# Hybrid decoder layer on eight cores: first w_in block between the pieces of x, shared sample cache rows, sample recurrence in six steps, looser attention banks

**Trace summary.** One profiled execution on the slowest core, in us unless ns is written; L12 is line 12 of the kernel. 1 busy time (PEld: TensorE's weight loads), 2 busy tenths in 40 slices (PEclk: granted clock), 3 DMA queues, 4 the chain that ended last, 5 costly groups with the idle time before them and its releaser, 6 DMA issues.

```text
span 2439.5 us, 42937 instructions; the slowest of 8 cores (2419.2 to 2439.5 us)
## 1 busy us (share of the span) xinstructions
PE 2249.0 (92%) x16384; PEld 1547.8 (63%) x16384; DVE 807.5 (33%) x1372; ACT 599.4 (25%) x1165; POOL 366.9 (15%) x501
## 2 busy tenths in 40 slices
PE   2999999999999998886688799999999999999997
PEld 0776566676677675563566466666666666666666
DVE  1122243533344313333233312333332324232336
ACT  2222053333222124445244212101101010101014
POOL 0000111221122002122344553000000000000000
PEclk8999999999999998896788799999999999999999
DMA  8577487999799752313552283633525151625303
GB/s 208 136 196 183 106 182 158 170 188 187 149 181 185 145 100 53 70 36 104 133 128 61 57 185 78 130 70 70 93 46 105 35 104 36 124 46 108 64 24 141
DMA packets 115419, 279.07 MB, mean 114 GB/s; under 512 B 12266, under 2 KB 61546, under 8 KB 104196
## 3 DMA queue, kind: packets, MB, share of 16 engines
q0 software_dynamic: 36800, 161.76, 38.1%
q1 hardware_dynamic: 78420, 114.57, 16.3%
HBM read 403.66 MB, written 34.38 MB: 180 GB/s over the span
## 4 chain that ended last, share of the span: by engine, by line
PE 82%; DMA 8%; issue 3%; ACT 2%; DVE 2%; SPq 2%; POOL 1%; DVEq 0%; ACTq 0%; POOLq 0%
PE ps L833 19%; PE ps L857 18%; PE ps L538 16%; PE ps L526 14%; PE ps L800 4%; PE ps L731 2%; DMA wblk_n<-wflat 2%; PE ps L749 2%; DMA v_own<-kout_k 2%; PE ps L600 1%; DMA k_own<-kout_k 1%; PE ps L762 1%; DMA sbias_c<-sbias 1%; DMA xres_o<-xT 1%; DMA xc_n<-xT 1%
## 5 line engine op out<-in xcount | busy, mean ns | idle before, releaser
L538 PE MATMUL ps<-wblk_n,hb_n 128*128 128x256 bf16 (+1 forms) x4288 | 489.9, 274 | 14.1 <-ACT kout_k L945 10.6
L538 PEld LDWEIGHTS ps<-wblk_n,hb_n 128*128 128x128 bf16 (+1 forms) x4288 | 415.5, 98 | 78.6 <-issue 20.8
L857 PE MATMUL ps<-HT_m,wd_m 128*128 128x348 bf16 (+3 forms) x3072 | 453.9, 310 | 0.3 <-ACT HT_m L1180 0.3
L833 PE MATMUL ps<-hb_n,wu_m 128*128 128x348 bf16 (+1 forms) x3072 | 452.7, 310 | 0.0
L526 PE MATMUL ps<-hb_n,wblk_n 128*128 128x512 bf16 (+4 forms) x2192 | 413.3, 349 | 0.0
L857 PEld LDWEIGHTS ps<-HT_m,wd_m 128*128 128x128 bf16 x3072 | 300.1, 98 | 151.6 <-issue 1.0
L833 PEld LDWEIGHTS ps<-hb_n,wu_m 128*128 128x128 bf16 x3072 | 300.2, 98 | 151.3 <-issue 0.2
L526 PEld LDWEIGHTS ps<-hb_n,wblk_n 128*128 128x128 bf16 (+1 forms) x2192 | 215.1, 99 | 187.4 <-issue 14.8
L1180 ACT ACTIVATE HT_m<-rl_m 128x348 bf16<-128x348 f32 (+1 forms) x192 | 94.4, 492 | 751.4 <-DVE rl_m L1517 751.4
L1537 DVE TENSOR_TENSOR x1T_o<-x1T_o,ps 128x348 f32<-128x348 f32 (+3 forms) x384 | 196.0, 515 | 238.2 <-PE ps L857 238.2
L1517 DVE SCALAR_TENSOR_TENSOR rl_m<-ps,rB_n 128x348 f32<-128x348 f32 (+1 forms) x192 | 99.7, 519 | 354.2 <-PE ps L833 354.2
(11 more groups left out here) (203 smaller groups left out, 1731.2 us busy)
## 6 DMA issues: line engine op xcount, KB each, us to landing
wblk_n<-wflat POOLq DMA_DIRECT2D x52, 1024.0 KB, 12.2
xc_n<-xT SPq DMA_DIRECT2D x80, 512.0 KB, 10.6
wu_m<-wu_flat POOLq DMA_DIRECT2D x16, 2048.0 KB, 12.9
wd_m<-w_down POOLq DMA_DIRECT2D x16, 2048.0 KB, 24.2
Kt_s<-ck POOLq DMA_DIRECT2D x32, 256.0 KB, 13.8
Vt_s<-cv POOLq DMA_DIRECT2D x32, 256.0 KB, 12.4
xres_o<-xT SPq DMA_DIRECT2D x16, 512.0 KB, 6.6
y_own<-ytok_f SPq DMA_DIRECT2D x8, 1024.0 KB, 3.9
```

What stands on the lines that cost most here:

```text
L538: ins = e.o.matmul(ps[0:m, 0:ncols], lhsT=hb[n % 2][:, kc, t0:t0 + m], rhs=wv[:, kc, 0:ncols], start=kc == 0, stop=kc == 15)
L833: ins = e.o.matmul(ps[:, 0:n], lhsT=ub[:, kc, fc * 128:(fc + 1) * 128], rhs=hT[:, kc, c0:c0 + n], start=kc == 0, stop=kc == 15)
L857: ins = e.o.matmul(ps[:, 0:n], lhsT=wd[g % 2][:, fc, dc * 128:(dc + 1) * 128], rhs=HT[g % 2][:, fc, c0:c0 + n], start=f8 == 0, stop=f8 == 7)
```

**Timings so far.**

| | us |
|---|---|
| time, median of 3 runs | 2439.15 (2438.8 to 2439.51) |
| profiled execution's own time | 2440.98 |
| its span, slowest core (core 1) | 2439.5 |
| spans of the other cores | 2419.2 to 2437.6 |
| TensorE busy | 2249.0 |
| VectorE, ScalarE, GpSimd busy | 807.5, 599.4, 366.9 |

**Reference program.**

```python
h = rmsnorm(x, attn_norm_w); proj = h @ w_in          # w_in: 2048 x 6160
gq, gk, gv, gg, glr, aq, ak, av = split(proj)         # 512 512 1024 1024 16 1024 1024 1024
# gated linear attention, 4 heads: S_t = diag(a_t) S_{t-1} + k_t^T v_t ; o_t = q_t S_t
log_a = log_sigmoid(glr @ w_gk_up + b_gk) / 16
# attention, 8 heads of 128: each query reads 129 keys at distance 1, 4 and 16, ALiBi bias,
# the three results combined by a softmax over their log-sum-exps
# sample tokens do both against their own state and their cache of 2048 keys and values
x = x + concat(rmsnorm(gla) * silu(gg), rmsnorm(att)) @ w_out
y = rmsnorm(x + square(relu(rmsnorm(x) @ w_up)) @ w_down)   # w_up: 2048 x 8192
# outputs: y, the new keys and values, the final states
```

**Change tried.** Seven edits, all together.

1. SP's start: each engine waits for the constant it needs (`d_nw`, `d_ones`) and for the others (`d_consts`) where they are first used. POOL issues only the first weight block at the start, the second after piece 9 of x and the third after piece 13. `pe_first` does the 9 x 16 products of the first block piece by piece behind the squares' products, two token tiles a bank, in banks 0 to 4; "ov 0 0" does nothing more on TensorE.
2. `kout` is three buffers of three tiles each, sent out with one DMA each (the last with two).
3. Dilation 1: the four tokens of a sequence share `Kt[0]` and `Vt[0]`; tokens 1 to 3 replace one row each, and the bias table `sbias` has a column set for each token.
4. "samp" is six steps spread between a tenth and eight tenths of a head's recurrence; the four transposes share a bank and one eviction, the four state products share two banks. For the last head "pre" stands right after the last gate product.
5. `pe_values` takes the second half's banks at unit 2, not 0.
6. VectorE adds a head's sums of squares after unit 9, not 10.
7. `pe_wout` does the first half (8 products) of five output tiles ahead of the second halves, not of three.

```diff
...
-        steps += rec + ([("pre",)] if h == 3 else []) + [("samp", h), ("norm", h)]
+        rec = spread(rec, [("samp", h, k) for k in range(6)], 0.1, 0.8)
+        if h == 3:
+            rec.insert(rec.index(fill[-1]) + 1, ("pre",))
+        steps += rec + [("norm", h)]
...
-    sbias = A0.alloc("sbias", [128, 24], F32)
+    sbias = A0.alloc("sbias", [128, 48], F32)
...
-    skhT = A2.alloc("skhT", [16, 128], BF16, 4)
+    skhT = A2.alloc("skhT", [16, 512], BF16)
...
-    kout = Arena(nc, A2s.off, "k").alloc("kout", [128, 256], F32, 3)
+    kout = Arena(nc, A2s.off, "k").alloc("kout", [128, 3, 256], F32, 3)
...
+    def pe_first(e, kc):
+
+        if kc == 0:
+            for b in range(5):
+                PS.take(e, ("first", b), S["kout"].at(0, 0, min(2 * b + 1, 8)))
+                for ti in range(2 * b, min(2 * b + 2, 9)):
+                    PS.of[("okv", 0, 0, ti)] = PS.of[("first", b)]
+        wv = wblk[0][:, 0:4096].rearrange("p (kc n) -> p kc n", kc=16)
+        e.wait_ge(*S["d_w0"].at(0))
+        pe_hT(e, 0, kc)
+        for ti in range(9):
+            m, last = 128 if ti < 8 else 16, ti % 2 == 1 or ti == 8
+            ins = e.o.matmul(PS.f32("okv", 0, 0, ti)[0:m, ti % 2 * 256:ti % 2 * 256 + 256], lhsT=hb[0][:, kc, ti * 128:ti * 128 + m], rhs=wv[:, kc, :],
+                             start=kc == 0 and ti % 2 == 0, stop=kc == 15 and last)
+            if kc == 15 and last:
+                ins.then_inc(*S["full"].hit("okv", 0, 0, ti))
+                if ti % 2:
+                    S["full"].also("okv", 0, 0, ti - 1)
+        S["full"].also("load", 0)
...
+                if n == 0:
+                    pe_first(e, st[2] - 1)
...
+            if n == 0:
+                pe_first(e, 15)
...
+                if which or c:
+                    pe_tm(e, 0, ("okv", which, c), 256, ti * 128, 128 if ti < 8 else 16, ("okv", which, c, ti), S["kout"].at(which, c, ti))
...
+        if k == 0:
+            ps = PS.take(e, ("sZ", h), S["sga"].at("se1", h))
+            e.wait_ge(*S["glr"].at(3, 2))
+            e.o.matmul(ps[0:16, 0:128], lhsT=glrT[0:17, 1024:1040], rhs=wgk[0:17, h * 128:(h + 1) * 128], start=True, stop=True).then_inc(*S["full"].hit("sZ", h))
...
+        elif k == 1:
+            ps = PS.take(e, ("sB", h), S["sga"].at("seB", h))
+            e.wait_ge(*S["sga"].at("slan", h))
+            e.o.matmul(ps[:, 0:16], lhsT=slan[:], rhs=Ub[:], start=True, stop=True).then_inc(*S["full"].hit("sB", h))
...
+        elif k == 4:
+            PS.take(e, ("sT", h), S["sga"].at("skhT", h))
             e.wait_ge(*S["sgp"].at("khat", h, 3))
-            e.o.transpose(PS.bf("sT", h, j)[0:16, 0:128], khat4[:, j, :], identb[:]).then_inc(*S["full"].hit("sT", h, j))
-            ps = PS.take(e, ("sS", h, j), S["sgd"].at("sout", h, j))
-            e.wait_ge(*S["sga"].at("skhT", h, j))
-            e.o.matmul(ps[:, 0:256], lhsT=skhT[j][:], rhs=gvh[0:16, 8, :], start=True, stop=True).then_inc(*S["full"].hit("sS", h, j))
+            for j in range(4):
+                ins = e.o.transpose(PS.bf("sT", h)[0:16, j * 128:(j + 1) * 128], khat4[:, j, :], identb[:])
+            ins.then_inc(*S["full"].hit("sT", h))
+        else:
+            e.wait_ge(*S["sga"].at("skhT", h))
+            for p in range(2):
+                ps = PS.take(e, ("sS", h, p), S["sgd"].at("sout", h, 2 * p + 1))
+                for jj in range(2):
+                    ins = e.o.matmul(ps[:, jj * 256:(jj + 1) * 256], lhsT=skhT[:, (2 * p + jj) * 128:(2 * p + jj + 1) * 128], rhs=gvh[0:16, 8, :], start=True, stop=True)
+                ins.then_inc(*S["full"].hit("sS", h, p))
...
-        if i == 0:
-            for hf in range(2):
-                PS.take(e, ("aN", h, hf), S["araw"].at(h, hf), fixed=4 + hf)
-                PS.take(e, ("aD", h, hf), S["atta"].at("aln", h, hf), fixed=6 + hf)
+        if i in (0, 2):
+            hf = i // 2
+            PS.take(e, ("aN", h, hf), S["araw"].at(h, hf), fixed=4 + hf)
+            PS.take(e, ("aD", h, hf), S["atta"].at("aln", h, hf), fixed=6 + hf)
...
-                    for p in range(3):
-                        pe_wo(e, dc, p, w, 0)
+
+                    for p in range(5):
+                        pe_wo(e, p // 3, p % 3, w, 0)
                 for p in range(3):
-                    if dc:
+                    if 3 * dc + p >= 5:
                         pe_wo(e, dc, p, w, 0)
...
-        e.wait_ge(*S["d_consts"].at(7))
+        e.wait_ge(*S["d_ones"].at())
...
+                q, m = ti // 3, 128 if ti < 8 else 16
+                c0 = 0 if which or c else ti % 2 * 256
                 e.wait_ge(*S["full"].at("okv", which, c, ti))
                 e.wait_ge(*S["rcol"].at(0))
-                if i >= 3:
-                    e.wait_ge(*S[f"d_ko{i % 3}"].at(i - 3))
-                    pw, pc, pt = (i - 3) // 36, (i - 3) // 9 % 4, (i - 3) % 9
-                    e.wait_ge(*S["kvs" if pt == 8 else "kbf"].at(pw, pc, pt))
-                e.o.activation(out=kout[i % 3][0:m, :], in_=PS.f32("okv", which, c, ti)[0:m, 0:256], func=AF.Copy, scale=rcol[0][0:m, ti:ti + 1]).then_inc(*S["kout"].hit(which, c, ti))
+                if which or c:
+
+                    pw, pc = (which, c - 1) if c else (0, 3)
+                    e.wait_ge(*S[f"d_ko{q}"].at(pw, pc))
+                    e.wait_ge(*S["kbf"].at(pw, pc, min(3 * q + 2, 7)))
+                    if q == 2:
+                        e.wait_ge(*S["kvs"].at(pw, pc, 8))
+                e.o.activation(out=kout[q][0:m, ti % 3, :], in_=PS.f32("okv", which, c, ti)[0:m, c0:c0 + 256], func=AF.Copy, scale=rcol[0][0:m, ti:ti + 1]).then_inc(*S["kout"].hit(which, c, ti))
...
+    def staged(e):
+
+        for q in range(3):
+            e.wait_ge(*S[f"d_ko{q}"].at(1, 3))
+        e.wait_ge(*S["kbf"].at(1, 3, 7))
+        e.wait_ge(*S["kvs"].at(1, 3, 8))
+
...
-            if h and i == 10:
+            if h and i == 9:
...
-
-        while issued[0] <= min(WINDEX[load] + 2, len(WPLAN) - 1):
+    def pool_w(e, load, ahead=2):
+
+        while issued[0] <= min(WINDEX[load] + ahead, len(WPLAN) - 1):
...
+            if kind == "nx" and n == 0 and st[2] in (9, 13):
+
+                e.wait_ge(*S["hx"].at(0, st[2]))
+                pool_w(e, ("okv", 0, 0), (st[2] - 5) // 4)
...
         r0 = 2048 + i - D * 128
-        if D == 1:
-            e.o.dma_start(out=t[0:112, :], in_=cache[j, r0:r0 + 112, :]).then_inc(*sem.hit(k))
-            e.o.dma_start(out=t[112:128 - i, :], in_=cache[j, r0 + 112:r0 + 128 - i, :]).then_inc(*sem.hit(k))
-            if i:
-                e.o.dma_start(out=t[128 - i:128, :], in_=new[4 * j:4 * j + i, :]).then_inc(*sem.hit(k))
+        if D > 1:
+            e.o.dma_start(out=t[:, :], in_=cache[j, r0:r0 + 127 * D + 1:D, :]).then_inc(*sem.hit(k))
+        elif i == 0:
+            e.o.dma_start(out=t[:, :], in_=cache[j, r0:r0 + 128, :]).then_inc(*sem.hit(k))
         else:
-            e.o.dma_start(out=t[:, :], in_=cache[j, r0:r0 + 127 * D + 1:D, :]).then_inc(*sem.hit(k))
+            e.o.dma_start(out=t[i - 1:i, :], in_=new[4 * j + i - 1:4 * j + i, :]).then_inc(*sem.hit(k))
 
...
+    def pool_gla_sample(e, h, k):
+        if k == 0:
+            if h:
+                e.wait_ge(*S["full"].at("sT", h - 1))
+            e.o.memset(khat4[:], 0.0).then_inc(*S["sgp"].hit("khat0", h))
+        elif k == 1:
+            e.wait_ge(*S["sgd"].at("skt", h))
+            if h:
+                e.wait_ge(*S["full"].at("sA", h - 1))
+            e.o.tensor_copy(out=sktb[:], in_=skt[:]).then_inc(*S["sgp"].hit("sktb", h))
+            e.wait_ge(*S["sgp"].at("khat0", h))
+            e.wait_ge(*S["sga"].at("sbl", h))
+            for j in range(4):
+                e.o.tensor_scalar_mul(out=khat4[:, j, 4 * j:4 * j + 4], in0=skt[:, 4 * j:4 * j + 4], scalar1=sbl[:, j:j + 1]).then_inc(*S["sgp"].hit("khat", h, j))
+        elif k in (2, 3):
+            for j in (0, 1) if k == 2 else (2, 3):
+                e.wait_ge(*S[f"d_s0{j}"].at(h))
+                if j >= 2:
+                    e.wait_ge(*S["full"].at("sO", h, j - 2))
+                elif h:
+                    e.wait_ge(*S["full"].at("sO", h - 1, j + 2))
+                e.o.tensor_copy(out=S0b[j % 2][:], in_=S0[j][:]).then_inc(*S["sgp"].hit("s0b", h, j))
...
+                if ti in (2, 5):
+                    e.wait_ge(*S["kout"].at(which, c, ti))
+                    e.o.dma_start(out=(k_o, v_o)[which][q * 384:(q + 1) * 384, cs].rearrange("(t p) n -> p t n", p=128), in_=kout[q][:]).then_inc(*S[f"d_ko{q}"].hit(which, c))
+                elif ti == 8:
+                    e.wait_ge(*S["kout"].at(which, c, 8))
+                    e.o.dma_start(out=(k_o, v_o)[which][768:1024, cs].rearrange("(t p) n -> p t n", p=128), in_=kout[2][:, 0:2, :]).then_inc(*S["d_ko2"].hit(which, c))
+                    e.o.dma_start(out=(ks_o, vs_o)[which][:, cs], in_=kout[2][0:16, 2, :]).then_inc(*S["d_ko2"].hit(which, c))
...
-        e.o.dma_start(out=nw[:], in_=nw_d).then_inc(*S["d_consts"].hit(0))
```

(23 more changed lines are left out.)

214 lines of the change are left out of this document (95 added, 119 removed).

**Predicted.** The prediction took TensorE as the bound, through its idle time and time at the lower clock. Its terms, 24 + 11 + 3 + 28 + 18 + 9 + 2 = 95 us, from 2440.98 gave 2346, adjusted to the median 2344 us; range 2318 to 2380.

**Outcome.** The kernel now needs 3.5% less time.

The changed kernel takes 2354.7 us (median; its executions lie between 2351.0 and 2356.6), the kernel before 2439.0 beside it on the same chip: a ratio of 0.9654, with an interval of 0.9637 to 0.9671, or 84.3 us less. The prediction said 2344, within 2318 to 2380.

A forecast was written before the change was run, and what follows sets the result against it.

The forecast's parts named there:

- 1. The start: Start of w_in: second block begins at 59.4 instead of 86.4 us; 24 us taken, bounds 7 to 31.
- Rival (a): Start: TensorE paces the first block at the lower clock, second block at 72 us, 13 us lost, 2357 us; chance 12%.
- 2. k and v: k and v blocks: late evictions, held by staging tiles' way out, mostly vanish; 11 us, 14.7 at most.
- 3. Shared rows: Prefix stages: fewer sample cache reads remove TensorE's two waits on a weight block; 3 us, bounds 0 and 3.4.
- 4. Heads 0 to 2: Sample tokens' recurrence: spread sample steps save 9.3 us a head, 28 us; bounds 15 and 36.
- 5. Head 3 and the entry: Last head and door to attention: sample step finishes before attention's loads, leaving the norm; 18 us, bounds 8 and 25.
- rival (b): Entry to attention: attention's loads, not the norm, open it; gain 8 instead of 18 us, 2354 us; chance 18%.
- 6. Attention: Attention: shorter waits at head changes and for sums of squares at unit 10; 9 us, bounds 3 and 22.
- rival (c): Attention: with fewer pauses the clock recovers, above 0.90; gain 22 instead of 9 us, 2331 us; chance 19%.
- 7. w_out: w_out: 16 more products fit under the wait for the last attention factors; 2 us, bounds 0 and 2.4.
- Rival (d): Recurrence: 24 spread sample steps stall TensorE, 6 us a step, 144 us lost, 2490 us; chance 4%.

The follow-up runs named there:

- the three experiments: Changed kernel with attention edits taken back: both 2386.9 us; sums of squares at unit 10 alone 2365.0 to 2367.8; numerator banks at first unit alone 2355.8 to 2358.7.

**Why the prediction was right or wrong, step by step.**

**1. The start** (27 to the second block, 24 net; measured 18.1 on the slowest core, 22.4 on the median one). The price of TensorE's part was right: the products between the pieces cost nothing on the path, the experiment with them behind puts 16 to 17 us on the median core (a round took 1.62 us instead of 1.42, and still less than the pieces' 1.9).

The last piece came 9 us later than worked out, and most of that has nothing to do with the deferred blocks: by "from there 13 pieces (22.6 us)" the fourth piece was due at 19.1 us and came at 23.4, and the next nine took 1.9 us each instead of 1.74, so 5.7 us were lost before the last three. Those took 17.4 us where the sum had 14.2 (three pieces and 9 us of blocks). With both blocks later still, the last piece came at 45.0 to 46.7 us on all cores, where pieces alone should have been there at 40: the pieces' own term was too small. The round-robin that the Trainium skill states (DMA: Bandwidth & Descriptors, section Queues, rings and completion order) had made the start later than my sum; the trace agrees in the direction, by 3.2 us in these last three pieces instead of its 1.5.

Rival (a) did not come: TensorE had a granted clock of 1.00 from 26 to 40 us at 9 products and 2 squares a piece. The loop of pauses and low clock of which the Trainium skill warns (TensorE: Matmul & The Clock Gate, section HAM oscillation — how this bites in real kernels) did not form there, but because TensorE had a backlog and was busy for 14.00 of these 14 us; bursts that fill four fifths of the time, on which I had argued, stand nowhere in this row. The last pieces came 7.4 and 6.2 us apart, and behind them the clock was 0.50 (58 to 68 us), as that section has it.

**2. k and v** (11): 11.6, and the step's own sign is there, one wait on the eviction of 1.5 us, for the bank, where there were seven. No experiment took this edit, or the one of w_out, back by itself; for both only the traces speak.

**3. Shared rows** (3): 0.6 to 4.1 by the traces, 2 by the experiment, none in the time.

**4. Heads 0 to 2** (28): 7.7, below the lower bound of 15. What was removed was sized rightly: from the last product to the next Z it is 3.5 us (929.33 to 932.84), forecast 3.2, before 13.7. Three prices beside it were too low. The inline products of a head cost 3.7 us instead of 2.2 (head 0, from the start of each step to the next projection: 0.3, 0.3, 0.4, 1.8, 0.3 and 0.5). The clock comes down at the two short pauses of the norm all the same: 32 products behind the next Z took 6.55 us, where the same 32 take 4.9 at full clock, so 1.7 of the 3.9 us a head stay lost. And "VectorE stands at the Sout step some 2 us" was 6.7 and 7.5, with TensorE 3.8 and 4.7 us behind it and 1.3 and 2.4 us of clock after that, in heads 0 and 1.

On the slowest core of each kernel these two took 65.7 and 68.0 us, where they had taken 64.6 and 69.0; head 2, where VectorE waited 1.6 us, took 60.9 instead of 68.7, near the 9.3 forecast. The price of VectorE's stand at the Sout step is the part that failed; the experiment with the states in place took the wait away and won 9 us in the time. Even then heads 0 to 2 gave 17.5 us on the median core and not 28. The other two prices, 1.5 us more of inline products and 1.7 of clock a head, do not explain this, as the sum had kept back 2.9 us a head; where the remaining 10 us went was not taken apart.

**5. Head 3 and the entry** (18): 15.5, as -9.2 and 24.7. The 4 us for six steps among six projections were 9.2. By the windows, 3.2 of them are idle time (11.8 us before, 15.0 after, with the new wait of 3.3 on ScalarE in it; the one of 3.7 on GpSimd is no new one, it was 4.8 before) and 6.0 are TensorE's busy time, the sample steps' products and a clock of 0.75 instead of 0.81. The states in place took 3 us off; moving two steps into head 2 took the wait on ScalarE away and shortened the other to 2.2, brought one of 4.7 on GpSimd's copies of the states, and left head 3 at 39.8 us, 2 over before. The entry itself came as worked out, 16.4 us on all eight cores; rival (b) did not come, as TensorE's only wait on a DMA there is 2.1 us, and the masks that the value products wait for stand behind the norm on VectorE and GpSimd. That the measured time is (b)'s 2354 is chance.

**6. Attention** (9): 27.1, above the bound of 22 and above rival (c)'s figure. The clock of 0.94 is what (c) named as its sign. The waits were sized at 11.5 less 2.5 given back, and 13 went; 14 us of clock were left out of the sum although the bound held them. I took "the pauses between its short products stay" as a reason that the clock stays too; the three experiments show that it is enough to shorten the pause at a head's change from 1.9 to 1.3 us, or to remove the one at unit 10, to bring the clock back.

**7. w_out** (2): -0.1. The waits on the attention factors fell from 8.8 us to 6.2, and the wait for the first residual sums (x1T) grew from 3.1 to 5.0: the gain stood in front of another wait.

Rival (d) did not come: the waits on the sample steps' own products sum to 7 us over 24 steps. The end came within 11 us of the forecast, but the forecast's account of it was wrong by twice that in two places.

**What to carry to other kernels.**

When small steps are spread into a full queue, price first whatever in them waits for a DMA: one wait at the head of an in-order engine holds all that is queued behind it, its length here went from 1.6 to 7.5 us from head to head, and writing the result in place can take the wait away at no cost in memory. Where TensorE's clock is below 1.00 over a whole stage, carry the busy time of its products at both levels as a term of the sum and not only as a bound, and take waits back one by one and in pairs: here the first of two to go won 28 or 19 us and the second 3 or 12, whichever came first. A load that is deferred to make room for another can be paid again where it is wanted: 5 us in the k and v blocks here, when both blocks were issued behind x.

**What the runs showed of the hardware.**

- The same program starts differently on the eight cores of one execution: the second block begins between 61.1 and 68.3 us, and the last piece of x is scaled between 50.5 and 58.0 (on core 5 the DMA engines' share is 0.98 to 1.00 from 23 to 58 us). The time is that of the slowest core, so an edit that narrows this (states in place: each of heads 0 to 2 within 2.1 us on all cores, where head 1 had ranged from 62.9 to 68.0) wins more than its median: the median core ended 7.4 us sooner, the time fell by 9.2.
- A state of 128 KB on its way out held VectorE 6.7 and 7.5 us in heads 0 and 1, where a weight block (2 MB read) was issued 3.5 us earlier, and 1.6 and 1.7 us in heads 2 and 3, where none was issued in the 15 us before. That the block is the reason was not tested by itself.
- Pauses act on the clock together. In attention seven pauses of 1.9 us instead of 1.3 left it at 0.93, seven more of up to 1.4 us at 0.95, both sets at 0.80, and the same 1442 products took 18 us longer.
